# Loading a hybrid layer's first weights by column slices, and copying its values to column blocks in three parts

### What does this kernel compute?

```python
h = jnp.einsum('btd,de->bte', x, w_in) + b_in
q_a, k_a, v_a, g_a, q_h, z_fwd, z_bwd, i_h, g_h = jnp.split(h, split_at, axis=-1)

o_a = neighbourhood_attention(heads_a(q_a), heads_a(k_a), heads_a(v_a), rpb)
#   for each block j of 16 query columns, over 8 rows x 32 key columns from kc0:
#   s = jnp.einsum('brqhd,brakhd->bhrqak', q_blk, k_blk) * scale, + bias inside the window
#   p = softmax(s);  outs.append(jnp.einsum('bhrqak,brakhd->brqhd', p, v_blk))
o_a = o_a * jax.nn.silu(g_a)

o_fwd = hgrn2_chunk_scan(qh, k_f, ih, logf_f)
o_bwd = flip(hgrn2_chunk_scan(flip(qh), flip(k_b), flip(ih), flip(logf_b)))
o_h = rms_norm_per_head(o_fwd + o_bwd) * hg_norm_gain * jax.nn.silu(g_h)
y = jnp.einsum('bte,ed->btd', jnp.concatenate([o_a, o_h], axis=-1), w_out) + b_out
r = layer_norm(DEEPNORM_ALPHA * x + y)
```

### Which lines change?

The columns of the key weights for two pairs of heads, and those of the query and gate weights for one pair, are loaded by themselves ahead of most of x; the rest of these weights is loaded after the last value block. TensorE makes the keys of a group of x right after the values of that group. Query and gate of unit 0 come after the fourth full group, and the keys of the two edges come last. VT becomes three tiles of 8, 8 and 4 value tiles; the first two lie in the space of OA, which the first final multiplication writes. The copy runs in three parts with 16 transfers each, VX keeps the tiles of a column block side by side, and each column block has its semaphore. The first exponential doesn't wait for the copy any more. The first bias table and one bias row wait for the first full group of x.

```diff
 @@ buffers
-    RB = [A(f"rb{i}", [128, 512], F32) for i in range(4)]
-    VT = A("vt", [128, 20, 512], BF16, at=vt_at)
+    RB = [A(f"rb{i}", [128, 512], F32) for i in range(2)]
+    VT = [A("vt0", [128, 2, 4, 512], BF16, at=oa_at), A("vt1", [128, 2, 4, 512], BF16, at=oa_at + 8192),
+          A("vt2", [128, 2, 2, 512], BF16)]
 @@ TensorE
+            xw = ("xg0h", "xg1", "xg2", "xg3", "xg4", "xg5l")
+            e.wait_ge(S["wv"], 32)
+            for g in range(6):
+                e.wait_ge(S[xw[g]], 16)
+                for T in range(4 * g, 4 * g + 4):
+                    if not 2 <= T < 22:
+                        continue
+                    b = ring()
+                    block8(PR[b][:, :], lambda k: XT[:, g, k, (T % 4) * 128:(T % 4) * 128 + 128], lambda k: W[0][:, k, :], S["av"])
+                    rel[b] = (S["vva"], T - 1)
+                if g == 1:
+                    e.wait_ge(S["wk0"], 16)
+                if g > 0:
+                    kblk(0, g % 5)
+                if g == 4:
+                    e.wait_ge(S["wq0"], 16)
+                    qblk(0)
+                    e.wait_ge(S["wg0"], 16)
+                    gblk(0)
...
-                if i == 0 and u == 0:
-                    e.wait_ge(S["vx"], 32 * 16)
+                if i == 0 and u < 4:
+                    e.wait_ge(S[f"vx{j}"], 12 * 16)
                     e.wait_ge(S["ipool"], 1)
...
+                if u == 4:
+                    e.wait_ge(S["wk"], 16)
+                if u == 3:
+                    e.wait_ge(S["wq"], 16)
+                    e.wait_ge(S["wg"], 16)
 @@ ScalarE
-                if x == 0:
-                    e.wait_ge(S["vx"], 32 * 16)
...
-            for i in range(5):
+            for i in range(1, 5):
                 kevac(0, i)
             qevac(0)
             tanh(0)
+            kevac(0, 0)
 @@ VectorE
             def final(u):
                 hp, j = u // 4, u % 4
+                if u == 0:
+                    for jj in range(4):
+                        e.wait_ge(S[f"vx{jj}"], 12 * 16)
...
+            for t in range(18):
+                values(t)
             gate(0)
+            values(18)
+            values(19)
 @@ GpSimd
             loadx(0, 256, 512, "xg0h")
             loadw(0, win, 1024, "wv", 0, 4)
             loadw(0, win, 1024, "wv", 4, 8)
-            for g in range(1, 5):
-                loadx(g, 0, 512, f"xg{g}")
+
+            loadw(1, win, 512, "wk0", 0, 8, 0, 256)
+            loadx(1, 0, 512, "xg1")
+            loadx(2, 0, 512, "xg2")
+            loadw(2, win, 0, "wq0", 0, 8, 0, 128)
+            loadw(3, win, 1536, "wg0", 0, 8, 0, 128)
+            loadx(3, 0, 512, "xg3")
+            loadx(4, 0, 512, "xg4")
             loadx(5, 0, 256, "xg5l")
-            loadw(1, win, 512, "wk")
-            loadw(2, win, 0, "wq")
-            loadw(3, win, 1536, "wg")
             e.memset(VX[:, 40 * 512:], 1.0).then_inc(S["ipool"], 1)
+            e.wait_ge(S["av"], 20)
+            loadw(2, win, 0, "wq", 0, 8, 128, 512)
+            loadw(3, win, 1536, "wg", 0, 8, 128, 512)
+            loadw(1, win, 512, "wk", 0, 8, 256, 512)
             loadx(0, 0, 256, "xg0l")
             loadx(5, 256, 512, "xg5h")
-            e.wait_ge(S["av"], 20)
             loadw(0, win, 3584, "wi")
 @@ the sync engine's queue
+            e.wait_ge(S["xg1"], 16)
             e.dma_start(out=STG[:, :], in_=d_tab[0]).then_inc(S["tab"], 16)
...
-            VXv = VX[:, 0:40 * 512].rearrange("p (kt j c) -> p kt j c", j=4, c=512)
-            VTv = VT[:, :, :].rearrange("p (kt a) c -> p kt a c", a=2)
-            for half in range(2):
-                e.wait_ge(S["vva"], 10 * (half + 1))
-                ks = slice(5 * half, 5 * half + 5)
+            VXv = VX[:, 0:40 * 512].rearrange("p (j kt c) -> p j kt c", j=4, c=512)
+            for part, (k0, k1) in enumerate(((0, 4), (4, 8), (8, 10))):
+                nk = k1 - k0
+                e.wait_ge(S["vva"], 2 * k1)
                 for j in range(4):
-                    for r in range(4):
-                        e.dma_start(out=VXv[32 * r:32 * r + 32, ks, j, :],
-                                    in_=VTv[(r % 2) * 64 + KC0[j]:(r % 2) * 64 + KC0[j] + 32, ks, r // 2, :]).then_inc(S["vx"], 16)
+                    for a in range(2):
+                        for b in range(2):
+                            c = 64 * b + KC0[j]
+                            e.dma_start(out=VXv[64 * a + 32 * b:64 * a + 32 * b + 32, j, k0:k1, :],
+                                        in_=VT[part][c:c + 32, a, :, :]).then_inc(S[f"vx{j}"], 16)
```

More of the change, by code:

```diff
@@ L104, in build_nc @@
     ONES16 = A("ones16", [1, 128], BF16)
+    oa_at = pos[0]
     OA = A("oa", [128, 4, NLOC], BF16)
@@ L120, in build_nc @@
     T16 = [A(f"t16{i}", [128, 2, TW], BF16) for i in range(2)]
-    vt_at = pos[0]
     PX = [A(f"px{i}", [128, 2, 496], F32) for i in range(2)]
     P16 = [A(f"p16{i}", [128, 2, 496], BF16) for i in range(3)]
-    RB = [A(f"rb{i}", [128, 512], F32) for i in range(4)]
-    VT = A("vt", [128, 20, 512], BF16, at=vt_at)
+    RB = [A(f"rb{i}", [128, 512], F32) for i in range(2)]
+    VT = [A("vt0", [128, 2, 4, 512], BF16, at=oa_at), A("vt1", [128, 2, 4, 512], BF16, at=oa_at + 8192),
+          A("vt2", [128, 2, 2, 512], BF16)]
     BVA = A("bva", [128, 512], F32, at=tg_at)
@@ L164, in dc @@
         return DER[:, i:i + 1]
-    names = ("cst bva bvh bout lnp wv wk wq wg wi wqh wzf wzb wgh wo0 wo1 xg0h xg0l xg5l xg5h xg1 xg2 xg3 xg4 "
-             "tab vx xn0 xn1 xn2 xn3 so0 so1 so2 so3 "
+    names = ("cst bva bvh bout lnp wv wk0 wq0 wg0 wk wq wg wi wqh wzf wzb wgh wo0 wo1 xg0h xg0l xg5l xg5h xg1 xg2 xg3 xg4 "
+             "tab vx0 vx1 vx2 vx3 xn0 xn1 xn2 xn3 so0 so1 so2 so3 "
              "ini ipool der lbe lbs lb1 lb2 "
@@ L183, in nk_of @@
             return 0 if u // 4 == 3 else (2 if u % 4 == 3 else 1)
-        kbank, qbank, gbank = [(20 + i) % 2 for i in range(5)], [25 % 2], [26 % 2]
-        at = 27
+        vbank, kbank, qbank, gbank = [], [], [], []
+        at = 0
+        for nv in (2, 4, 4, 4, 4):
+            vbank += [(at + i) % 2 for i in range(nv)]
+            at += nv
+            if nv == 4:
+                kbank.append(at % 2)
+                at += 1
+        qbank.append(at % 2)
+        gbank.append((at + 1) % 2)
+        vbank += [at % 2, (at + 1) % 2]
+        kbank.append(at % 2)
+        at += 5
         for u in range(15):
             kbank += [(at + i) % 2 for i in range(nk_of(u))]
-            at += nk_of(u) + 2
-            qbank.append((at - 2) % 2)
-            gbank.append((at - 1) % 2)
+            at += nk_of(u)
+            qbank.append(at % 2)
+            gbank.append((at + 1) % 2)
+            at += 2
         @block.tensor
@@ L211, in block8 @@
                 ins.then_inc(sig, 1)
[L214 to L222, removed]
             nk = [0]
@@ L250, in gblk @@
                 rel[b] = (S["vgt"], u + 1)
-            e.wait_ge(S["wk"], 16)
-            for i in range(5):
[L254 to L258, removed]
+            xw = ("xg0h", "xg1", "xg2", "xg3", "xg4", "xg5l")
[17 more added lines that the diff above has]
+                    gblk(0)
             def scores(u, i):
@@ L283, in values @@
                     last = len(STEPS[i]) - 1
-                    o = (kt * 4 + j) * 512 + hp * 128
+                    o = (j * 10 + kt) * 512 + hp * 128
                     for nd in range(2):
@@ L662, in _ @@
             e.wait_ge(S["bva"], 16)
-            for t in range(20):
-                e.wait_ge(S["av"], t + 1)
-                e.tensor_tensor(out=VT[:, t, :], in0=PR[t % 2][:, :], in1=BVA[:, :], op=ALU.add).then_inc(S["vva"], 1)
             def gate(u):
@@ L708, in final, with values @@
                                 in1=RB[u % 2][:, :].rearrange("p (r c) -> p r c", c=16), op=ALU.mult).then_inc(S["fin"], 1)
+            def values(t):
+                e.wait_ge(S["av"], t + 1)
+                e.tensor_tensor(out=VT[t // 8][:, t % 2, t % 8 // 2, :], in0=PR[vbank[t]][:, :], in1=BVA[:, :], op=ALU.add).then_inc(S["vva"], 1)
+            for t in range(18):
+                values(t)
             gate(0)
+            values(18)
+            values(19)
             for u in range(16):
@@ L891, in _, with loadw @@
         def _(e):
-            def loadw(slot, src, c0, sig, k0=0, k1=8):
-                e.dma_start(out=W[slot][:, k0:k1, :], in_=src[:, k0:k1, c0:c0 + 512]).then_inc(S[sig], 16)
+            def loadw(slot, src, c0, sig, k0=0, k1=8, a=0, b=512):
+                e.dma_start(out=W[slot][:, k0:k1, a:b], in_=src[:, k0:k1, c0 + a:c0 + b]).then_inc(S[sig], 16)
             def loadx(g, c0, c1, sig):
```

### Where does the old version spend its time?

One profiled execution on the slowest core, in us unless ns is written; L12 is line 12 of the kernel. 1 busy time (PEld: TensorE's weight loads), 2 busy tenths in 40 slices (PEclk: granted clock), 3 DMA queues, 4 the chain that ended last, 5 costly groups with the idle time before them and its releaser, 6 DMA issues.

```text
span 684.7 us, 11873 instructions; the slowest of 8 cores (681.4 to 684.7 us)
## 1 busy us (share of the span) xinstructions
PE 513.1 (75%) x3488; PEld 242.2 (35%) x3488; DVE 490.5 (72%) x856; ACT 395.6 (58%) x643; POOL 191.9 (28%) x142
## 2 busy tenths in 40 slices
PE   0598769889887856788888886477787886887791
PEld 0143334444444332344444443233333332333230
DVE  1133029999999895687777787678788899889572
ACT  1000446676756525667776776678867766775432
POOL 6000001221222140012233223012104464447477
PEclk9999879999999869999999999688899999899896
DMA  9999973130315581000000004600301212121333
GB/s 171 186 152 243 249 133 109 56 101 9 109 55 98 106 122 30 1 2 1 2 0 2 1 1 90 97 2 1 124 1 43 82 61 94 65 90 63 123 123 123
DMA packets 32414, 53.42 MB, mean 78 GB/s; under 512 B 1632, under 2 KB 26336, under 8 KB 32224
## 3 DMA queue, kind: packets, MB, share of 16 engines
q0 software_dynamic: 19808, 17.83, 18.4%
q1 hardware_dynamic: 12544, 34.84, 15.4%
HBM read 56.86 MB, written 8.39 MB: 95 GB/s over the span
## 4 chain that ended last, share of the span: by engine, by line
DVE 29%; ACT 24%; issue 17%; PE 15%; DMA 7%; POOL 2%; SPq 2%; DVEq 1%; ACTq 1%; POOLq 0%
PE pr L210 8%; DMA xt<-xT 5%; ACT y L599 4%; DVE y L752 4%; ACT x L603 3%; ACT sig L601 3%; ACT x L597 3%; PE ps L210 3%; DVE rb L700 3%; DVE p L692 3%; SPq L991 2%; DMA vx<-vt 2%; DVE y L754 2%; DVE p L686 2%; ACT x L559 2%
## 5 line engine op out<-in xcount | busy, mean ns | idle before, releaser
L210 PE MATMUL ps<-xt,w 128*128 128x512 bf16 x576 | 150.8, 409 | 0.2 <-ACT x L597 0.2
L210 PE MATMUL pr<-w,xt 128*128 128x512 bf16 x352 | 84.0, 391 | 29.1 <-DMA w<-w_in 24.5
L210 PE MATMUL pr<-xt,w 128*128 128x512 bf16 x384 | 95.1, 395 | 4.3 <-DMA w<-w_in 4.3
L210 PEld LDWEIGHTS ps<-xt,w 128*128 128x128 bf16 x576 | 55.0, 103 | 63.5 <-issue 16.2
L916 POOL TENSOR_TENSOR rb<-tg,rb 128x512 f32<-128x512 f32 x16 | 29.6, 1849 | 158.7 <-DVE rb L700 158.7
L955 POOL TENSOR_TENSOR s<-yr,cm 128x384 bf16<-128x384 f32 x32 | 26.4, 826 | 169.8 <-DVE yr L797 169.8
L524 ACT ACTIVATE px<-ps 128x928 f32<-128x928 f32 (+1 forms) x48 | 46.2, 962 | 39.8 <-PE ps L266 32.9
L494 ACT ACTIVATE kx<-pr,cst 128x512 bf16<-128x512 f32 (+1 forms) x48 | 26.5, 614 | 69.6 <-PE pr L231 58.9
L210 PEld LDWEIGHTS pr<-w,xt 128*128 128x128 bf16 x352 | 34.9, 100 | 73.4 <-issue 36.5
L700 DVE RECIPROCAL rb<-pv 128x256 f32<-128x256 f32 x32 | 55.8, 1747 | 0.0
L970 POOL TENSOR_TENSOR lnb<-lnb,lnp 128x1024 f32<-128x1024 f32 x16 | 40.9, 2554 | 49.2 <-ACT lnb L630 49.2
(11 more groups left out here) (109 smaller groups left out, 1020.1 us busy)
## 6 DMA issues: line engine op xcount, KB each, us to landing
stg<-tab SPq DMA_DIRECT2D x12, 896.0 KB, 4.6
w<-w_in POOLq DMA_DIRECT2D x8, 1024.0 KB, 25.2
lnb<-xN SPq DMA_DIRECT2D x16, 512.0 KB, 3.5
out<-lnb SPq DMA_DIRECT2D x16, 512.0 KB, 2.8
vx<-vt SPq DMA_DIRECT2D x32, 160.0 KB, 12.0
xt<-xT POOLq DMA_DIRECT2D x4, 1024.0 KB, 36.2
xt<-xT POOLq DMA_DIRECT2D x4, 512.0 KB, 63.7
w<-w_out POOLq DMA_DIRECT2D x2, 1024.0 KB, 15.6
```

The source lines that it names most:

```text
L210: ins = e.matmul(out, lhsT=lhs(k), rhs=rhs(k), start=(k == 0), stop=(k == 7))
```

### What were the times without the change?

| | before |
|---|---|
| median of 3 runs | 686.36 us |
| profiled execution | 686.27 us, span of the slowest core 684.7 us |
| spans of the 8 cores | 681.4 to 684.7 us |
| TensorE busy | 513.1 us, 75% |
| VectorE busy | 490.5 us, 72% |
| ScalarE busy | 395.6 us, 58% |
| GpSimd busy | 191.9 us, 28% |
| chain that ended last | DVE 29%, ACT 24%, issue 17%, PE 15%, DMA 7% |

### Did it help?

The kernel now needs 0.84% more time.

| | before | after |
|---|---|---|
| median of 6 runs each | 686.19 us | 690.70 us |
| ratio, 95% interval | | 1.0084, 1.006 to 1.0109 |
| profiled execution | 686.27 us | 690.63 us |
| spans of the 8 cores | 681.4 to 684.7 us | 678.4 to 689.0 us |
| first exponential of the fourth unit, 8 cores | 120.2 to 122.8 us | 119.2 to 128.6 us |

What follows compares the result with a forecast made beforehand. The opening was taken as the bound: loads first, then a value copy. Value products starting near 87 to 88 instead of 98.79 us gain 11 us, and all later work shifts along: 686.4 - 11 = 675 us, likeliest 669 to 682.

Steps and rivals of the forecast that it cites:

- opening loads and the copy bound this stage: Opening: loads first, then the value copy; old scores start at 85.94 us, first exponential 93.67, value products 98.79.
- the narrow slices let keys, query and gate fill the gaps of TensorE: Opening: narrow weights loaded ahead let key, query and gate blocks fill the time between groups of x.
- 87 to 88: Start of value products, in us, instead of 98.79: 11 us gained.
- The failing step: Opening loads: 13 MB moved by the fourth full group of x, about 62.5 us at 3.6 us per MB.
- First scores near 80 and the first exponential near 81: End of the opening: scores near 80 us instead of 85.94, exponential near 81 instead of 93.67.
- The sum: After the fourth full group of x, 10 blocks at 1.74 us on TensorE: scores near 80 us.
- Everything later shifts along whole: After value products start: the later chain through VectorE shifts whole, keeping the 11 us gain, 686.4 to 675 us.
- the collision of the copy's last part with the rest of the loads: Risk after the last value block: 48 copies and queued weight rests collide; part of the 688 us case.
- The other side that was named: Strongest opposing case: collisions, final-multiply wait and cold starts give back all 11 us and a little more, 688 us.
- the final multiply of the first unit: First unit: its final multiply waits for all four column blocks; part of the 688 us case.
- The cold start between groups: Opening, between groups of x: the cold start costs again; part of the 688 us case.

Runs made afterwards that it cites:

- both repairs: Changed kernel with the copy's first part held until x's fourth full group landed, and remaining weights and x edges queued behind the last x: 682.92 us, ratio 0.9966.

### Why was the prediction wrong?

The main cause of the measured 0.8% slow-down is that the new order makes the DMA engines' work collide with itself twice, where the kernel before had a queue that ran on without a pause. First, the copy of the first 8 value tiles, with rows of 4 KB, runs beside the third full group of x (512 tokens, 2 MB of float32): that group took 16.2 us instead of 6.8, and TensorE stood still for 12.8 us (all on core 0, the slowest; 7.4 to 12.8 on the eight). Second, the rest of the query, gate and key weights and the edges of x wait for the last value block, while the engines are a third busy (share 0.35 at 70 to 80 us), and then run beside the last copies and a bias table: from the first value product to the fourth of the 16 attention units (each has three steps of scores, exponential and value products) it took 29.7 us instead of 24.0. Taking away either collision alone (the first by holding the copy back, the second by queueing the loads without the pause) brought the kernel from 690.7 to 684.7 us, a ratio of 0.9993 or 0.9992 to the kernel before; taking away both gave 682.9 us, 0.9966, and 681.0 us in the executions in which no core had a lowered clock.

- **That opening loads and the copy bound this stage, and that the narrow slices let keys, query and gate fill the gaps of TensorE: right.** With the copy's first part held and the rest of the loads kept out of the way, value products started at 86.2 to 88.6 us, where the prediction had 87 to 88 and the kernel before 96.3 to 98.8. That the figure itself was met is partly luck: the first exponential came at 82.4 to 84.7 us and not near 81, but the value products needed 3.8 us behind it and not 5, and they waited for no copy.
- **The failing step: x would land at 3.6 us per MB as before, with the fourth group there at 62.5 us, and TensorE by then done with all that came earlier.** The price stands in no row as it is; in the kernel before, 2 MB of x took 6.6 to 8.7 us on the eight cores and 2 MB of weights 7.9 to 8.4, and where the copy ran beside them it had rows of 1 KB. In the changed kernel the third group came at 60.6 and the fourth at 66.8 us. With the first part of the copy held the fourth landed at 60 us, near the figure given; with the copy at the same time but in rows of 1 KB the third took 10 us instead of 16.2. The prediction had counted the longer rows as a gain of the copy only, and left out from whom it is taken: from 53 to 60 us the copy's queue moved 456 packets with 1.24 MB and the queue of x 511 with 0.51 MB; with rows of 1 KB it was 917 packets with 0.84 MB and 918 with 0.87 MB. The Trainium skill (DMA: Bandwidth & Descriptors, Queues, rings and completion order) says that each engine takes turns between its queues packet by packet. The trace agrees, with nearly as many packets from one queue as from the other in both kernels; that longer rows make larger packets, and so buy one queue more bytes a turn, is read from these counts.
- **The narrow slices were counted by their bytes.** The query and gate slices, 1 MB of float32, took 5.6 us (38.8 to 44.4) and not 3.6, and pushed the third group into the copy's stretch. With them behind the fourth group the time was 683.3 us. Likewise the two bias tables and a bias row moved off the start: TensorE began 4.9 us sooner, but the second group of x then took 10.3 us beside the first table, where it had taken 7.9, and beside the second table the third group took 10 us and not 6.8 even with the copy held back. What the tables cost in time by themselves no run shows.
- **First scores near 80 and the first exponential near 81: wrong by 10 us,** 90.78 and 91.25, most of it the 12.8 us wait. The sum put 10 blocks behind the fourth group. But when the third came at 60.8 us, 15 blocks were still to do, and at 1.74 us each they alone end at 86.9. They took 30.0 us and not 26.1: the clock was low behind the wait (0.84 from 60 to 71 us), and TensorE waited 0.82 us for the gate and 1.81 for the last keys, for which the sum had no term. With the copy held back the scores came at 82.6 to 85.4 us on the eight cores.
- **"Everything later shifts along whole": wrong, by 5.8 us.** The value products started at 98.8 us as before (11 us sooner was forecast), but the fourth unit came 5.8 us late. The prediction named the collision of the copy's last part with the rest of the loads as a risk but took none of it into the sum. That burst, issued at 87.8 us, lengthened the landing of the third bias table from 5.8 to 10.2 us on the same core and left value products waiting 3.7 us for the copy; behind either wait TensorE's clock was low (0.54 and 0.66). With those loads queued ahead of the pause, the value products' wait fell to at most 1.0 us.
- **The other side that was named (collisions, 688 us) came true in kind and nearly in size,** though not by the final multiply of the first unit: it was named as waiting for all four column blocks, and no row shows such a wait. The cold start between groups, named with it, did come: behind a wait of 4.12 us for x, 32 matmuls took 8.75 us with the clock at 0.83, and they take 7.07 at the full clock.
- **One core is not eight.** Before, the cores reached the fourth unit within 2.6 us of each other, after within 9.4. The median core lost 2.1 us there and the slowest 5.8, and the metric is the slowest.

### What carries over to other kernels?

When loads are reordered to start work sooner, put every transfer of the stretch on one time line, those between SBUF tiles too, and ask of each moved one what it now runs beside: a price per MB read from an old stretch holds only for the same company, with the same row lengths. A queue of prefetches that has to wait for a buffer should have everything that needs no buffer ahead of that wait, since an idle stretch of the DMA engines is paid for later. And judge an earlier start by a milestone some units on, over all cores, for the gain at the first exponential (2.4 us here) had turned into a loss (5.8 us) three units later.

### What did the runs show of the hardware that was not expected?

- Row length of one DMA stream set how fast another went: beside a copy of 2 MB in rows of 4 KB, 2 MB of x took 11.8 to 16.4 us on the eight cores; beside the same copy in rows of 1 KB, 9.9 to 11.6; with no copy at the time, 9.6 to 10.3 (a bias table in rows of 7 KB was there in all three). The queues moved nearly equal numbers of packets, 511 and 456 or 918 and 917 in 7 us, whatever their size.
- With the same program on eight cores, transfers in a full stretch land at different times: the longest wait for a group of x was 7.4 us on core 4 and 12.8 us on core 0 of one execution.
- A clean opening isn't all of the time: with the fourth unit 9 us earlier than before on the median core, the kernel with the rest of the loads behind the table ended at 685.8 us. Of these 9 us 6.4 went in the fourth unit on the slowest core (17.3 against 10.9); the following two took 11.1 and 10.6 us instead of 9.6 each, with the granted clock at 0.83 and 0.91 around them (112 to 132 and 132 to 152 us), after TensorE had waited for the weights.
- TensorE's granted clock stayed near 0.81 (0.79 to 0.83) on two cores of eight from 88 to 240 us, with the six others at 0.94 to 1.00 in the same program, and eight matmuls took 2.27 us there instead of 1.90; four of the ten executions of that kernel (both repairs) had such cores.
